# A decoder step on one core: a third raw buffer, gelu first, routing rows without a loop, early h tiles

### Which function is being tuned?

```python
h = x + heads @ w_out
hn = rms_norm(h, g_ffn)
# per block of tokens
q = (xt @ w_q).reshape(TB, PEER_HEADS, 2, PEER_HALF)
s = jnp.einsum('thpd,hpnd->thpn', q, sub_keys)
sv, si = lax.top_k(s, K)                      # K = 16 of 128 keys, per half
cand = sv[:, :, 0, :, None] + sv[:, :, 1, None, :]
best, pos = lax.top_k(cand.reshape(TB, PEER_HEADS, K * K), K)
gate = jax.nn.softmax(best, axis=-1)
act = gelu(einsum('td,ted->te', xt, u[idx]))  # u, v: 16384 x 2048
out = h + einsum('te,ted->td', gate * act, v[idx])
y = rms_norm(out, g_final)
```

### What does the change do?

`route`: a third raw buffer; row m uses buffer m % 3 and its load is issued when row m - 3 is split. ScalarE's row begins with gelu of row m, then rounds the second half of row m + 2, issues the store, moves a gate array if there is one, and rounds the first half of row m + 3. The 68 early rows are laid out one after the other, in three parts per token tile; the exponentials come after the first part and the queries after the second. The group rows keep their loop. `experts`: `total` outlives the stage and its second half is not stored; the first two h tiles of `finish` are loaded into the raw u buffers in the block before the last. `finish`: another order of tiles, its own buffer for every h tile, stores issued by SyncE instead of GpSimd.

```diff
+        raw = raw + [sb("rt_raw", [P, KC, P])]
...
-        def rows(eng, begin, end, row):
-
-            with eng.Fori(begin // 4, end // 4) as i:
-                for s in range(4):
-                    row(i * 4 + s, s % 2)
+        def rows(begin, end, row):
+
+            for m in range(begin, end):
+                row(0, m)
...
-            def row(r, s):
-                sp.wait_ge(u_split_pool, r * 2 + 6)
-                load(r + 2, r + 2, s)
+            def row(g, m):
+                sp.wait_ge(u_split_pool, m * 2 + 6)
+                load(0, m + 3, m + 3)
...
-            def row(r, s):
-                u_hi(r + 2, s, 0)
-                act.wait_ge(hot_stored[s], r * 8 + 8 * (2 - s))
-                act.wait_ge(dotted, r * 2 + 6)
+            def row(g, m, arrays=False):
+                s = m % 2
+                act.wait_ge(hot_stored[s], row_of(g, m) * 8 + 8 * (2 - s))
+                act.wait_ge(dotted, row_of(g, m) * 2 + 6)
                 act.sem_inc(c.held, 1)
                 act.activation(hot[:, s, :], c.bank[:, 5 + s, 0:SPARSE], ACT.Gelu).then_inc(hot_ready, 1)
-                u_hi(r + 2, s, 1)
+                u_hi(g, m + 2, 1)
...
+                if arrays:
+                    move_arrays(g, m - LATE)
+                if not (isinstance(g, int) and row_of(g, m) + 3 >= N_KEYS + FIRST_ROWS):
+                    u_hi(g, m + 3, 0)
...
-                exps(i)
+                tile_rows(i, 0, row)
+                exps(i)
+                tile_rows(i, 1, row)
                 if i < TILES - 2:
                     queries(i + 2)
-                tile_rows(act, i, row)
+                tile_rows(i, 2, row)
...
+FINISH_TILES = (P, 2 * P, 3 * P, TOKENS - P, 0)
...
             turn(BLOCKS - 2, 1)
+            for s in range(2):
+                sp.wait_ge(u_split, N_KEYS - 1 + s)
+                sp.dma_start(raw_u[s][:, :, :], c.d.h_t[:, :, FINISH_TILES[s]:FINISH_TILES[s] + P]).then_inc(h_here, 16)
             turn(BLOCKS - 1, 2)
+            sp.wait_ge(h_here, 32)
...
-            store(1)
-            pool.wait_ge(total_stored, 32)
+            pool.wait_ge(total_stored, 16)
...
-            sp.dma_start(rows[:, :, :], c.d.proj[0:SPARSE, 0:D].rearrange("(i p) d -> p i d", p=P)).then_inc(rows_here, 16)
-            for i, at in enumerate(ROUTE_TILES):
-                if i >= 2:
-                    sp.wait_ge(turned, i - 1)
-                sp.dma_start(h[:, i % 2], c.d.h_t[:, :, at:at + P]).then_inc(h_here[i % 2], 16)
+            for i in range(2, TILES):
+                sp.dma_start(h[i], c.d.h_t[:, :, FINISH_TILES[i]:FINISH_TILES[i] + P]).then_inc(h_here[i], 16)
```

More of the change, by code:

```diff
@@ L1407, in route @@
         keyed = sem("rt_keyed")
-        raw_here, hot_stored = [[sem(f"rt_{x}{s}") for s in range(2)] for x in ("raw_here", "hot_stored")]
+        raw_here, hot_stored = [[sem(f"rt_{x}{s}") for s in range(n)] for x, n in (("raw_here", 3), ("hot_stored", 2))]
         u_rounded, u_split_pool, u_split_dve, dotted, hot_ready = (
@@ L1416, in route, with tile_rows @@
         stored_hot = sparse_hot(c).rearrange("(r e t) -> r e t", e=P, t=SPARSE)
-        def rows(eng, begin, end, row):
-            with eng.Fori(begin // 4, end // 4) as i:
-                for s in range(4):
-                    row(i * 4 + s, s % 2)
-        def tile_rows(eng, i, row):
-            rows(eng, EARLY_ROWS + i * TILE_ROWS, EARLY_ROWS + (i + 1) * TILE_ROWS, row)
+        def rows(begin, end, row):
+            for m in range(begin, end):
+                row(0, m)
+        def tile_rows(i, part, row):
+            begin = EARLY_ROWS + i * TILE_ROWS + part * TILE_ROWS // 3
+            rows(begin, begin + TILE_ROWS // 3, row)
         def group_rows(eng, row):
@@ L1431, in group_rows, with row_of, load, group_row @@
                 for j in range(GROUP_ROWS):
-                    row(g, j, g * GROUP_ROWS + (LATE + j), j % 2, False)
+                    row(g, LATE + j)
             for j in range(GROUP_ROWS):
-                row(GROUPS - 1, j, N_KEYS - GROUP_ROWS + j, j % 2, True)
+                row(GROUPS - 1, LATE + j)
+        def row_of(g, m):
+            return g * GROUP_ROWS + m
         @block.sync
         def _(sp):
-            def load(row, r, s):
+            def load(g, m, row):
                 sp.sem_inc(c.held, 1)
-                sp.dma_start(raw[s][:, :, :], c.d.u_t[bass.ds(row, 1)].rearrange("a p k e -> (a p) k e")).then_inc(raw_here[s], 16)
-            def row(r, s):
-                sp.wait_ge(u_split_pool, r * 2 + 6)
-                load(r + 2, r + 2, s)
[L1446 to L1449, removed]
+                sp.dma_start(raw[m % 3][:, :, :], c.d.u_t[bass.ds(row, 1)].rearrange("a p k e -> (a p) k e")).then_inc(raw_here[m % 3], 16)
+            def row(g, m):
+                sp.wait_ge(u_split_pool, m * 2 + 6)
+                load(0, m + 3, m + 3)
+            def group_row(g, m):
+                j = m - LATE
+                sp.wait_ge(u_split_dve, g * (2 * GROUP_ROWS) + (j * 2 + 6))
+                if isinstance(g, int) and row_of(g, m) + 3 >= N_KEYS:
+                    if row_of(g, m) + 3 < N_KEYS + FIRST_ROWS:
+                        load(g, m + 3, row_of(g, m) + 3 - N_KEYS)
                 else:
-                    load(r + 2, r + 2, s)
+                    load(g, m + 3, row_of(g, m) + 3)
                 if j == GROUP_STEPS:
@@ L1459, in _ @@
             sp.dma_start(number[:, :], c.d.number).then_inc(const_here, 16)
-            load(0, 0, 0)
-            load(1, 1, 1)
-            rows(sp, 0, LATE, row)
+            for m in range(3):
+                load(0, m, m)
+            rows(0, LATE, row)
             group_rows(sp, group_row)
@@ L1481, in exps, with u_hi @@
                 act.activation(weight[:, i % 2, :, :], weight[:, i % 2, :, :], ACT.Exp).then_inc(exped, 1)
-            def u_hi(r, s, h):
-                act.wait_ge(raw_here[s], r * 8 + 8 * (2 - s))
-                act.wait_ge(dotted, r * 2 + (h + 1))
+            def u_hi(g, m, h):
+                act.wait_ge(raw_here[m % 3], g * (16 * GROUP_ROWS // 3) + (m // 3 * 16 + 16))
+                act.wait_ge(dotted, row_of(g, m) * 2 + (h + 1))
                 act.sem_inc(c.held, 1)
-                act.activation(u[HI][s][:, halves[h], :], raw[s][:, halves[h], :], ACT.Copy).then_inc(u_rounded, 1)
-            def row(r, s):
-                u_hi(r + 2, s, 0)
-                act.wait_ge(hot_stored[s], r * 8 + 8 * (2 - s))
-                act.wait_ge(dotted, r * 2 + 6)
+                act.activation(u[HI][m % 2][:, halves[h], :], raw[m % 3][:, halves[h], :], ACT.Copy).then_inc(u_rounded, 1)
+            def row(g, m, arrays=False):
+                s = m % 2
+                act.wait_ge(hot_stored[s], row_of(g, m) * 8 + 8 * (2 - s))
+                act.wait_ge(dotted, row_of(g, m) * 2 + 6)
                 act.sem_inc(c.held, 1)
                 act.activation(hot[:, s, :], c.bank[:, 5 + s, 0:SPARSE], ACT.Gelu).then_inc(hot_ready, 1)
-                u_hi(r + 2, s, 1)
-                act.wait_ge(hot_ready, r + 3)
+                u_hi(g, m + 2, 1)
+                act.wait_ge(hot_ready, row_of(g, m) + 3)
                 act.sem_inc(c.held, 1)
-                act.dma_start(stored_hot[bass.ds(r, 1)].rearrange("a e t -> (a e) t"), hot[:, s, :]).then_inc(hot_stored[s], 16)
+                act.dma_start(stored_hot[bass.ds(row_of(g, m), 1)].rearrange("a e t -> (a e) t"), hot[:, s, :]).then_inc(hot_stored[s], 16)
+                if arrays:
+                    move_arrays(g, m - LATE)
+                if not (isinstance(g, int) and row_of(g, m) + 3 >= N_KEYS + FIRST_ROWS):
+                    u_hi(g, m + 3, 0)
             def move_arrays(g, q):
@@ L1507, in move_arrays, with group_row @@
                                c.bank[:, b:b + 2, :].rearrange("p b (t i) -> p i (b t)", i=N_KEYS), ACT.Copy).then_inc(arrays_moved, 1)
[L1509 to L1512, removed]
+            def group_row(g, m):
+                row(g, m, m - LATE < GROUP_STEPS)
             act.sem_inc(score_ready, 1)
             queries(0)
-            for n in range(2):
-                u_hi(0, 0, n)
+            u_hi(0, 0, 0)
+            u_hi(0, 0, 1)
             scores(0)
             queries(1)
-            for n in range(2):
-                u_hi(1, 1, n)
-            rows(act, 0, EARLY_ROWS, row)
+            u_hi(0, 1, 0)
+            u_hi(0, 1, 1)
+            u_hi(0, 2, 0)
+            rows(0, EARLY_ROWS, row)
             for i in range(TILES):
@@ L1533, in _, with u_lo @@
         def _(pool):
-            def u_lo(r, s):
+            def u_lo(g, m):
                 for h in range(2):
-                    pool.wait_ge(u_rounded, r * 2 + (h + 1))
-                    pool.sem_inc(c.held, 1)
+                    pool.wait_ge(u_rounded, m * 2 + (h + 1))
                     at = slice(None), halves[h], slice(None)
```

(131 more changed lines are left out.)

### What did one profiled run look like?

One profiled execution on the slowest core, in us unless ns is written; L12 is line 12 of the kernel. 1 busy time (PEld: TensorE's weight loads), 2 busy tenths in 40 slices (PEclk: granted clock), 3 DMA queues, 4 the chain that ended last, 5 costly groups with the idle time before them and its releaser, 6 DMA issues. The chain is left out here.

```text
span 4112.8 us, 69718 instructions
## 1 busy us (share of the span) xinstructions
PE 3730.6 (91%) x26360; PEld 3640.9 (89%) x26360; DVE 2420.1 (59%) x3100; ACT 1250.7 (30%) x1319; POOL 1986.0 (48%) x1194
## 2 busy tenths in 40 slices
PE   6999967578969899899998999999999999999994
PEld 6999955458968899899998999999999999999993
DVE  5222135440033998244444887888877888778774
ACT  3111024311222554434433332333322333323321
POOL 1000023204434878878873555555554555555541
PEclk8999976668989999999999999999999999999996
DMA  4222111123312555555556888888888888878876
GB/s 159 96 96 96 47 57 34 57 77 135 125 57 103 179 179 183 184 203 203 200 198 244 306 314 309 311 301 317 307 308 304 305 320 301 307 296 312 310 266 209
DMA packets 256200, 855.06 MB, mean 208 GB/s; under 512 B 26832, under 2 KB 109456, under 8 KB 182642
## 3 DMA queue, kind: packets, MB, share of 16 engines
q1 hardware_dynamic: 183278, 542.34, 37.0%
q0 software_dynamic: 49504, 288.04, 17.9%
q10 hardware_dynamic: 23332, 23.56, 1.7%
HBM read 788.55 MB, written 65.25 MB: 208 GB/s over the span
## 5 line engine op out<-in xcount | busy, mean ns | idle before, releaser
L1862 POOL DMA_INDIRECT fetched<-in_v,at x256 | 516.3, 2017 | 520.1 <-DVE total L1983 453.9
L1983 DVE SCALAR_TENSOR_TENSOR total<-fetched,coef_s,total 128x2048 f32<-128x2048 f32 x256 | 601.8, 2351 | 174.9 <-DMA fetched<-in_v,at 147.6
L2051 PE MATMUL bank<-coef_hi,act_hi 128*128 128x320 f32 x2048 | 636.7, 311 | 22.6 <-DVE coef_lo L1970 11.8
L2051 PE MATMUL bank<-coef_lo,act_hi 128*128 128x320 f32 x2048 | 634.4, 310 | 0.0
L2051 PE MATMUL bank<-coef_hi,act_lo 128*128 128x320 f32 x2048 | 634.2, 310 | 0.0
L1866 POOL DMA_INDIRECT hot_s<-hot_scratch,at x256 | 424.7, 1659 | 306.0 <-DVE coef_s L1976 227.4
L2051 PEld LDWEIGHTS bank<-coef_hi,act_hi 128*128 128x128 f32 x2048 | 386.4, 189 | 25.4 <-DVE act_lo L1959 10.6
L1918 ACT ACTIVATE hot<-bank 128x320 f32<-128x320 f32 x128 | 55.9, 437 | 1120.2 <-PE bank L108 1084.8
L1548 POOL TENSOR_SCALAR rt_first<-rt_number,picks_t 128x128 f32<-128x128 f32 x320 | 348.9, 1103 | 81.9 <-PE bank L1751 81.8
L108 PE MATMUL bank<-act_hi,first_hi 128*128 128x320 f32 (+1 forms) x1152 | 355.3, 308 | 34.8 <-DVEq L1332 30.3
L2051 PEld LDWEIGHTS bank<-coef_lo,act_hi 128*128 128x128 f32 x2048 | 386.6, 189 | 0.0
(11 more groups left out here) (369 smaller groups left out, 9793.7 us busy)
## 6 DMA issues: line engine op xcount, KB each, us to landing
first_raw<-in_u_t SPq DMA_DIRECT2D x128, 1024.0 KB, 5.0
other_raw<-in_u_t SPq DMA_DIRECT2D x128, 1024.0 KB, 6.7
raw_v<-in_v SPq DMA_DIRECT2D x128, 1024.0 KB, 7.7
gates_scratch<-rt_space SPq DMA_DIRECT2D x5, 4096.0 KB, 12.2
gates<-gates_scratch SPq DMA_DIRECT2D x64, 320.0 KB
proj_raw<-in_w_in SPq DMA_DIRECT2D x7, 2496.0 KB, 9.6
mh_raw<-in_w_out SPq DMA_DIRECT2D x16, 1024.0 KB, 4.9
hot_scratch<-rt_hot ACTq DMA_DIRECT2D x128, 128.0 KB, 1.7
```

Of the source, the lines that this page charges most:

```text
L1862: pool.indirect_dma_start(fetched[:, k % 2, :], None, c.d.v, bass.IndirectOffsetOnAxis(ap=at[:, s, k:k + 1], axis=0)).then_inc(fetched_her ...
L1983: dve.scalar_tensor_tensor(out=total[:, :], in0=fetched[:, k % 2, :], scalar=coef_s[:, k:k + 1], in1=total[:, :], op0=ALU.mult, op1=ALU.ad ...
L2051: last = pe.matmul(c.bank[:, 4 + m, 0:DENSE], v_chunk(a, q % 2, r, m), coef[z][:, r, :], start=(r == 0 and n == 0), stop=(r == ROWS - 1 an ...
```

### How long did it take before?

| | |
|---|---|
| time, median of 3 runs | 4116.74 us (4110.97 to 4124.94) |
| the profiled execution | 4114.48 us, span 4112.8 us |
| PE busy | 3730.6 us (91%) |
| DVE, ACT, POOL busy | 2420.1, 1250.7, 1986.0 us |
| DMA | 208 GB/s over the span |

### What did the forecast say?

The prediction took TensorE to bound the routing stage, though with gaps waiting for low parts. 42 us there plus 15 us in the last block made 57 us, 4116.7 to 4060 us, between 4034 and 4086 us 8 times in 10.

### Did it help?

The edit saved 2.2% of the run time.

The kernel took 4029.27 us (median of 4 runs, 4026.70 to 4030.67) against 4120.84 us before on the same chip: ratio 0.9783, 95% interval 0.9767 to 0.9799. The profiled execution took 4030.67 us with a span of 4029.0 us; PE was busy for 3716.1 us (92%).

A forecast was written before the change was run, and what follows sets the result against it.

The forecast's parts named there:

- 42 us from the routing: Routing stage: 30 to 36 of 39.6 us and 8 to 10 of 13.1 us of TensorE's waits come back.
- 15 us from the last block: Last block: 15 of the 22 us in two waits for h (13.85 and 8.29 us) counted as gain.
- ScalarE's table loads: Looped routing rows: some 2.6 us per four-row turn, 17 turns, 44 us of ScalarE's time, close to TensorE's lost 39.6 us.
- The forecast's share, 30 to 36 of 39.6 us: Looped routing rows: the part of TensorE's waits for GpSimd's low parts of u expected back.
- 8 to 10 us: Routing's group rows: the part expected back of TensorE's 13.1 us of waits for VectorE's low parts.
- The gain vector of the norm and the first row of totals: Last block's start: both still have to land there, so only 15 of the 22 us were counted.
- The fear for the way to the other side: Loop-free rows: fetch stalls of one us per row over 68 rows, GpSimd's limit takes the rest: 4130 us; slower 0.03.
- the sum: Whole kernel: 42 us from routing plus 15 us from the last block, 57 us off 4116.7 us.

### Why was the prediction right in kind and too small?

The direction was right: 4060 us were forecast, 57 us faster, and the kernel took 4029.27 us, 91.6 us faster and below the range (4034 to 4086 us). The third buffer was rightly named. What failed is the size of two terms, 42 us from the routing (61.9 measured) and 15 us from the last block (26.2 measured), and the weight given to ScalarE's table loads.

**Main cause.** The third raw buffer. With it taken out and all else of the change kept, the kernel took 4086.31 us, 57.0 us more (medians from two chips); in the two stretches of routing rows (early: up to the first gate-array product; late: from there to the last row product) it cost 49.3 us, out of the 61.9 us that the whole change gained there. The other 12.6 us came without the third buffer; with the old order and the rows laid out alone it was 14.2 us in the early rows. With two buffers every second row goes round a chain (load, rounding, split, next load into the same buffer). SyncE's load issues before (start, duration):

```profile
1559.92 0.33 SPq L1440 DMA_DIRECT2D other_raw<-in_u_t  x1
1566.72 0.33 SPq L1440 DMA_DIRECT2D first_raw<-in_u_t  x1
1571.46 0.33 SPq L1440 DMA_DIRECT2D other_raw<-in_u_t  x1
1582.99 0.33 SPq L1440 DMA_DIRECT2D first_raw<-in_u_t  x1
```

In the turn from 1559.92 us ScalarE rounded from 1565.22 us, GpSimd split until 1571.23 us, and the next load was issued at 1571.46 us: 11.5 us, while TensorE needs 96 matmuls at 0.117 us, 11.2 us, for two rows. There was no lead. The next turn of the other buffer, with a table load and a slow split on its way, took 16.3 us. The slow split is GpSimd's: its pair of halves takes 4.8 us alone and 8.1 us beside VectorE's products (timeline before, GpSimd and VectorE):

```profile
1566.47 4.76 POOL L1539 TENSOR_TENSOR other_lo<-other_raw,other_hi 128x1024 fp32r<-128x1024 f32 x2
1574.64 8.09 POOL L1539 TENSOR_TENSOR first_lo<-first_raw,first_hi 128x1024 fp32r<-128x1024 f32 x2 [3.41 <-ACT first_hi L1487]
```

```profile
1576.03 8.84 DVE L1615 TENSOR_TENSOR rt_space<-rt_space,rt_top_atf 128x2048 f32<-128x2048 f32 x2
```

This is where most of TensorE's loss lay. Before, 18 of the 136 halves that GpSimd split took over 2.8 us, each of them beside a VectorE instruction on two tensors. TensorE lost 51.8 us just ahead of and within the products of the halves (gaps from start to start), and 34.0 us of that lay at these 18. After the change 25 halves are that slow (such a pair still takes 8.12 us), and 3.3 us are lost at them; TensorE's listed waits for GpSimd are 3.2 us in all instead of 39.6. So GpSimd was not made faster: the third buffer gives the lead that hides it. The Trainium skill, "GPSIMD Engine Reference", section "Key points", says that GpSimd shares its SBUF interfaces with VectorE and contends with VectorE instructions that have two SBUF inputs; this trace agrees, with 2.4 us for a lone half against 3.7 and 4.4 us in that pair.

**The cause weighted wrongly: the table loads.** The forecast counted two function-table loads in each of 17 loop turns, 44 us of ScalarE's time, and set them beside the 39.6 us that TensorE lost in the looped rows as close to it. Laying the rows out alone, which leaves six of those 34, gave 14.2 us in the early rows, loop and loads together. With three buffers, kernels with 34 table loads in the early rows took 406.2 and 407.3 us for them (406.4 with 11). With two buffers, table loads ahead of the wait for a raw load cost nothing that shows (437.0 us against 436.5), and about 22 us put between the landing (the end) of a load and the rounding cost 6.8 us, in one run. So far as these runs show, a table load cost time only where it stood on the way from landing to rounding and there was no lead.

**The step that failed: 42 us from the routing, measured 61.9 us.** The forecast took TensorE's listed waits for the low parts (39.6 us in the looped rows, 13.1 us in the group rows) as a ceiling and part of them as the gain. That view measures from the modelled end of a matmul, 0.28 us after its start, though the next one starts 0.117 us later, and it leaves short gaps out. Counted from start to start (gaps of over 0.16 us, less 0.117 us each), the early rows lost 55.1 us before, not the 41.9 us of the waits there, and 10.6 us after: 81% came back. The forecast's share, 30 to 36 of 39.6 us (76 to 91%), was right, and what it was taken of was too small. In the late rows 8 to 10 us were forecast and 17.6 us came. There five waits for VectorE's low part, 13.1 us as listed and 13.9 us from start to start, went whole and not in part. Each came after a 4 MB store of gates that is issued just ahead of a raw load, and the load lands late behind it (issues at 1815.69 and 1816.41 us before, KB, us to landing):

```profile
gates_scratch<-rt_space SPq DMA_DIRECT2D x1, 4096.0 KB, 13.1
other_raw<-in_u_t SPq DMA_DIRECT2D x1, 1024.0 KB, 15.1
```

The five loads behind such a store took 14.2 to 15.9 us, where the median was 5 us. After the change they still take 14.3 to 15.8 us, but TensorE no longer waits; with the third buffer taken out again five such waits of 11.0 us are back.

**The last block: 15 us forecast, 26.2 us measured.** Only the two waits for h, 13.85 and 8.29 us, were counted, and 15 of their 22 us as gain. The first transpose gained the whole first wait, 14.3 us (from the stage's start to it: 14.4 us before, 0.04 us after). From the first output on it took 33.5 us before and 28.4 us after, 5.1 us less. Left out of the sum was the store of the totals with its wait, 6.9 us: from VectorE's last addition to the totals (its end at 4047.34 us) to the stage's start 7.8 us before, 0.9 us after. Before (timeline, start and duration):

```profile
4047.64 0.57 POOL L1890 DMA_DIRECT2D proj_scratch<-total  x1 [7.38 <-DVE total L1983]
4055.14 0.37 SPq L2093 DMA_DIRECT2D fi_rows<-proj_scratch  x1
```

The gain vector of the norm and the first row of totals, for which time was set aside, held nothing up. With these stages alone the kernel was 23.5 us faster.

**What did not come.** The fear for the way to the other side, that 6500 instructions laid out would stall on their own fetch, did not come true in the rows: one us per row would have been 68 us, and TensorE lost 10.6 us in all in the early rows. Against the sum, the expert stage took 6.9 us more, which the forecast had at nothing.

### What carries over to other kernels?

Add up one full turn of a buffer (load, landing, every step until it is free) and compare it with the time the bound engine needs for as many rows as there are buffers. When the two are about equal, as here (11.5 and 11.2 us), each late step becomes a wait, and one more buffer can hide several causes at once: here slow splits, late loads and table loads. That a side engine's cost vanishes with the buffer does not say which of them had caused the waits; that is read at the waits themselves. Size a stall from start to start of the bound engine's work, not by the listed idle time.

### What was not expected of the hardware?

The expert loop, whose code for TensorE is unchanged, ran slower in every kernel with the routing rows laid out: 1801.6 to 1808.4 us from first to last product in nine profiles, against 1797.5 and 1795.9 us in the two whose rows were looped. The view of its source line shows what TensorE waited for before it (us, times). Before:

```profile
  DVE coef_lo L1970: 18.5, 9
  issue: 8.1, 6
```

After:

```profile
  DVE coef_lo L1986: 23.8, 18
  issue: 17.2, 15
```

These two rows have about twice as many stops; those under "issue", 1.35 and 1.15 us on average, have no wait in the profile that explains them. From start to start, the stops of over 0.5 us ahead of these products went from 11 to 19 and from 26.0 to 33.6 us, about as much as the stage grew (6.9 us). The Trainium skill, "Runtime: NRT & Kernel Launch", section "Instruction fetch mechanics", says that a taken branch whose target is outside the two pages at hand stops the engine for a fetch; where code lies has changed here, but no run moved it alone, so the cause is open.
